# A fourth seven-product quad in nine of the eleven gate/up pairs of a Trainium2 encoder kernel

**Profiler page.** The page is one execution under the profiler, slowest core; times in us unless marked ns, Lnnn a source line. Parts: engine busy times, 40 slices in busy tenths (PEclk is TensorE's granted clock), DMA queues, the critical chain, the costliest instruction groups (busy, mean ns, idle before and its releaser), DMA issues.

```text
span 2175.0 us, 27428 instructions
## 1 busy us (share of the span) xinstructions
PE 2164.2 (100%) x10475; PEld 1807.4 (83%) x10475; DVE 1727.3 (79%) x2055; ACT 1202.1 (55%) x1650; POOL 211.3 (10%) x248
## 2 busy tenths in 40 slices
PE   9999999999999999999999999999999999999998
PEld 7888888888888888888888888888888888888886
DVE  6776676888888887887866667768888888888887
ACT  6445554655556555555544555546655555555554
POOL 0031120100000000000001311200000000000000
PEclk9999999999999999999999999999999999999999
DMA  9654445756775676666666544557567667756674
GB/s 345 211 175 173 173 170 179 224 189 205 248 223 189 216 244 195 223 210 219 223 212 203 178 164 165 181 176 224 189 225 238 195 197 248 227 184 214 226 218 179
DMA packets 131843, 449.93 MB, mean 207 GB/s; under 512 B 15105, under 2 KB 15745, under 8 KB 131329
## 3 DMA queue, kind: packets, MB, share of 16 engines
q1 hardware_dynamic: 115344, 416.40, 54.2%
q0 software_dynamic: 15072, 28.84, 7.8%
q10 hardware_dynamic: 1296, 2.94, 0.4%
HBM read 441.84 MB, written 2.10 MB: 204 GB/s over the span
## 4 chain that ended last, share of the span: by engine, by line
PE 98%; DVE 1%; ACT 1%; POOL 0%; issue 0%; DMA 0%; ACTq 0%; DVEq 0%
PE bank L1646 18%; PE bank L1648 18%; PE bank L1647 18%; PE bank L1620 14%; PE bank L1658 7%; PE bank L1660 7%; PE bank L1659 7%; PE bank L1623 7%; PE bank L1811 1%; PE bank L1770 1%; PE bank L1793 1%; PE bank L1749 0%; POOL o_rms L559 0%; PE bank L1779 0%; ACT whi L627 0%
## 5 line engine op out<-in xcount | busy, mean ns | idle before, releaser
L627 ACT ACTIVATE whi<-raw 128x1024 fp32r<-128x1024 f32 x592 | 621.5, 1060 | 448.6 <-PE bank L1648 258.7
L1012 DVE TENSOR_TENSOR wlo<-raw,whi 128x1024 fp32r<-128x1024 f32 x592 | 719.0, 1231 | 159.1 <-ACT whi L627 147.8
L633 ACT ACTIVATE whi<-raw 128x1024 fp32r<-128x1024 f32 x376 | 346.5, 948 | 251.3 <-PE bank L1648 161.3
L1019 DVE TENSOR_TENSOR wlo<-raw,whi 128x1024 fp32r<-128x1024 f32 x376 | 396.6, 1088 | 97.0 <-ACT whi L633 93.9
L1620 PE MATMUL bank<-xg,whi 128*128 128x512 f32 x1280 | 406.8, 399 | 0.9 <-DVE wlo L1231 0.9
L1646 PE MATMUL bank<-whi,xg 128*128 128x512 f32 x1024 | 402.7, 393 | 0.0
L1648 PE MATMUL bank<-whi,xg 128*128 128x512 f32 x1024 | 399.1, 390 | 0.0
L1647 PE MATMUL bank<-wlo,xg 128*128 128x512 f32 x1024 | 398.9, 390 | 0.0
L1623 PEld LDWEIGHTS bank<-xg,wlo 128*128 128x128 f32 x1280 | 240.4, 188 | 56.9
L1623 PE MATMUL bank<-xg,wlo 128*128 128x256 f32 x1280 | 252.1, 278 | 0.0
L1648 PEld LDWEIGHTS bank<-whi,xg 128*128 128x128 f32 x1024 | 192.2, 188 | 40.2
(11 more groups left out here) (158 smaller groups left out, 2769.0 us busy)
## 6 DMA issues: line engine op xcount, KB each, us to landing
raw<-w_gu_dram SPq DMA_DIRECT2D x352, 512.0 KB, 5.9
raw<-w_in_dram SPq DMA_DIRECT2D x188, 512.0 KB, 4.5
raw<-w_down_dram SPq DMA_DIRECT2D x176, 512.0 KB, 4.9
raw<-w_out_dram SPq DMA_DIRECT2D x64, 512.0 KB, 4.4
raw<-w_gu_dram POOLq DMA_DIRECT2D x64, 256.0 KB, 6.7
raw<-w_down_dram POOLq DMA_DIRECT2D x30, 256.0 KB, 4.2
swapped<-qk POOLq DMA_DIRECT2D x32, 128.0 KB, 2.7
x_t<-x_t_dram SPq DMA_DIRECT2D x8, 256.0 KB, 6.4
```

Source lines behind the costliest of these rows:

```text
L627: act.activation(whi[:, blk.slot(k)], raw[:, slot, half * UNIT_KT:(half + 1) * UNIT_KT, :], ACT.Copy).then_inc(hi_ready, 1)
L633: act.activation(whi[:, quad.slot(n), 0:tiles.stop - tiles.start], raw[:, quad.raw(), tiles, :], ACT.Copy).then_inc(hi_ready, 1)
L1012: dve.tensor_tensor(wlo[:, blk.slot(k)], raw[:, slot, half * UNIT_KT:(half + 1) * UNIT_KT, :], lo_bits(whi[:, blk.slot(k)]), ALU.subtract) ...
L1019: dve.tensor_tensor(wlo[:, quad.slot(n), into], raw[:, quad.raw(), tiles, :], lo_bits(whi[:, quad.slot(n), into]), ALU.subtract).then_inc( ...
```

**Timings so far.**

- time, median of 3: 2177.03 us (2176.74 to 2177.07)
- profiled execution: its time, its span: 2176.82 us, 2175.0 us
- TensorE busy: 2164.2 us, 100% of the span
- VectorE busy: 1727.3 us, 79%
- ScalarE busy: 1202.1 us, 55%
- GpSimd busy: 211.3 us, 10%
- granted TensorE clock: 0.999 of full speed

**Reference program.**

```python
D_MODEL, SEQ, DEPTH = 2048, 256, 2
D_FF = -(-8 * D_MODEL // (3 * 256)) * 256          # 5632
for l in range(DEPTH):
    ...                                             # mixer, x = x + ... @ w_out[l]
    h = rmsnorm(x, norm_ffn[l])
    x = x + (jax.nn.silu(h @ w_gate[l]) * (h @ w_up[l])) @ w_down[l]
return rmsnorm(x, norm_final)
```

**Modification.** Pairs 1 to 9 of each layer (`GU_FOURS`, 18 pairs in all) take four quads and eight plain units instead of three and ten. Their order is new on all engines: the quads' first and second parts alternate with plain units, which stood in a row before. The places of `raw` are now given by a plan of their own (`load_four`), with a wait for each load. The second pair of `ev` tiles is used by odd blocks, so SiLU and the hidden product write in place and the wait between them is gone. The buffer for the quads' token forms grows from three to four. The first and the last pair keep their quads, and the last takes over a new order of head work. All low parts are made by VectorE, as before.

```diff
+GU_FOUR_ORDER = [("left", 4), ("right", 4), ("first", 0), ("first", 1), ("left", 5), ("second", 0), ("first", 2),
+                 ("right", 5), ("second", 1), ("first", 3), ("left", 6), ("second", 2), ("right", 6), ("second", 3),
+                 ("left", 7), ("right", 7)]
+GU_FOURS = range(1, NGU // 2 - 1)
...
+        a, b, c, d = plan.rotation
+        place_of_units(4, a)
+        place_of_quad(0, b)
+        place_of_quad(1, c)
+        place_of_units(5, d)
+        place_of_quad(2, a)
+        self.blocks[0].load[6] = Load(plan, d, 0, whole=False)
+        place_of_quad(3, b)
+        self.blocks[1].load[6] = Load(plan, d, 1, whole=False)
+        place_of_units(7, c)
+        plan.rotation = [a, d, b, c]
...
         @block.vector
...
+            def gu_four(pair, prior):
+
+                left, right = pair.blocks
+                q0, q1, q2, q3 = (pair.quads[k] for k in range(4))
+                layer, before = prior.layer, [b.i for b in prior.blocks]
+                split(left, 4, 5)
+                gates_ups(prior, 0, 1)
+                gates_ups(prior, 1, 0)
+                gates_ups(prior, 1, 1)
+                hidden_products(layer, before[0], 0)
+                hidden_products(layer, before[0], 1)
+                split(right, 4, 5)
+                split_quad(q0, 0, slice(0, 2))
+                hidden_products(layer, before[1], 0)
+                hidden_products(layer, before[1], 1)
+                split_quad(q0, 1, slice(2, 3))
+                hidden_low(layer, before[0])
+                first_sum(q0)
+                first_parts(q1)
+                other_sums(q0)
+                split(left, 5, 6)
+                hidden_low(layer, before[1])
+                first_sum(q1)
+                second_parts(q0)
+                first_parts(q2)
+                other_sums(q1)
+                split(right, 5, 6)
+                second_parts(q1)
+                first_sum(q2)
+                first_parts(q3)
+                other_sums(q2)
+                split(left, 6, 7)
+                second_parts(q2)
+                first_sum(q3)
+                split(right, 6, 7)
+                other_sums(q3)
+                second_parts(q3)
+                split(left, 7, 8)
+                split(right, 7, 8)
+                gu_fold(pair)
+                gates_ups(pair, 0, 0)
...
         @block.tensor
...
+            def gu_four(pair):
+                left, right = pair.blocks
+                q0, q1, q2, q3 = (pair.quads[k] for k in range(4))
+                plain(left, 4)
+                turn_hidden(pair.layer, 2 * pair.i - 2)
+                plain(right, 4)
+                turn_hidden(pair.layer, 2 * pair.i - 1)
+                first_products(q0)
+                first_products(q1)
+                plain(left, 5)
+                second_products(q0)
+                first_products(q2)
+                plain(right, 5)
+                second_products(q1)
+                first_products(q3)
+                plain(left, 6)
+                second_products(q2)
+                plain(right, 6)
+                second_products(q3)
+                plain(left, 7)
+                plain(right, 7)
```

More of the change, by code:

```diff
@@ L94, with __init__ @@
 N_CONST = C_SUB + DEPTH
+class Load:
+    def __init__(self, plan, place, half, whole=True):
+        self.place, self.half = place, half
+        prior = plan.at_place[place]
+        self.before = [prior[h] for h in ((0, 1) if whole else (half,)) if prior[h] is not None]
+        if whole and half == 1:
+            self.before = []
+        self.landed = 16 if prior[half] is None else prior[half].landed + 16
+        prior[half] = self
+        self.last = None
 class Block:
@@ L116, in raw @@
     def raw(self, k):
-        return self.load[k] // 2 % NRAW, self.load[k] % 2
+        return self.load[k].place, self.load[k].half
     def landed(self, k):
-        return 16 * (self.load[k] // 2 // NRAW + 1)
+        return self.load[k].landed
     def bank(self, j):
@@ L138, in raw @@
     def raw(self):
-        return self.load // 2 % NRAW
+        return self.loads[0].place
     def landed(self):
-        return 16 * (self.load // 2 // NRAW + 1)
+        assert self.loads[0].landed == self.loads[1].landed
+        return self.loads[0].landed
 FOLD_STEPS = {"gu": 3, "down": 6}
@@ L157, in __init__ @@
         self.quads = {}
+        self.fours = order is GU_FOUR_ORDER
+        self.quad_loads = {}
+        if self.fours:
+            self.load_four(plan)
         for part, k in order:
@@ L162, in __init__ @@
                 plan.quads += 1
-                q.load = plan.loads
-                plan.loads += 2
+                q.loads = self.quad_loads[k] if self.fours else plan.next_place()
                 plan.places[q.raw()] += 1
@@ L168, in __init__ @@
                 q = self.quads[k]
-                q.split += [plan.split_unit(q.load), plan.split_unit(q.load)]
+                q.split += [plan.split_unit(q.loads), plan.split_unit(q.loads)]
             else:
@@ L173, in __init__, with load_four, place_of_units, place_of_quad @@
         self.sums_taken = plan.taken[max(q.split[-1] for q in self.quads.values())][1]
+    def load_four(self, plan):
+        def place_of_units(k, place):
+            for half, block in enumerate(self.blocks):
+                block.load[k] = Load(plan, place, half)
+        def place_of_quad(k, place):
+            self.quad_loads[k] = [Load(plan, place, 0), Load(plan, place, 1)]
+        a, b, c, d = plan.rotation
[9 more added lines that the diff above has]
+        plan.rotation = [a, d, b, c]
 class Plan:
     def __init__(self):
-        self.loads = self.tiles = self.lows = self.units_taken = self.quads = self.pair_count = self.fold_steps = 0
+        self.tiles = self.lows = self.units_taken = self.quads = self.pair_count = self.fold_steps = 0
         self.taken = []
-        self.last_split = {}
+        self.rotation, self.half_load = list(range(NRAW)), None
+        self.at_place = [[None, None] for _ in range(NRAW)]
         self.places = [0] * NRAW
@@ L203, in __init__ @@
                         if name == "gu":
-                            pair = Pair(self, i // 2, made[-2:], GU_LAST_ORDER if i == NGU - 1 else GU_ORDER)
+                            pair = Pair(self, i // 2, made[-2:], GU_FOUR_ORDER if i // 2 in GU_FOURS
+                                        else GU_LAST_ORDER if i == NGU - 1 else GU_ORDER)
                         else:
@@ L209, in __init__, with split_unit @@
                         self.blocks.append(pair)
-    def split_unit(self, load, block=None, last=False):
+    def split_unit(self, loads, block=None, last=False):
         if last:
@@ L216, in split_unit, with next_place @@
             self.taken.append(("unit", self.units_taken))
-        self.last_split[load // 2] = len(self.taken) - 1
-        return len(self.taken) - 1
+        n = len(self.taken) - 1
+        for load in loads:
+            load.last = n
+        return n
+    def next_place(self):
+        place = self.rotation.pop(0)
+        self.rotation.append(place)
+        return [Load(self, place, 0), Load(self, place, 1)]
     def unit(self, block, k):
@@ L222, in unit @@
             block.first_unit = k
-        block.load[k] = self.loads
-        self.loads += 1
-        block.split[k] = self.split_unit(block.load[k], block, k == block.units - 1)
+        if k not in block.load:
+            if self.half_load is None:
+                block.load[k], self.half_load = self.next_place()
+            else:
+                block.load[k], self.half_load = self.half_load, None
+        block.split[k] = self.split_unit([block.load[k]], block, k == block.units - 1)
 def build_program(nc, x, x_t_d, w_in, w_out, w_gu, w_down, consts_d, lambdas_d, tables_d, ident_d, gain_d, out):
@@ L431, in cols_of, with wait_for_split @@
         return slice(COLS * c, COLS * (c + 1))
+    def wait_for_split(engine, n):
+        engine.wait_ge(weights_ready, n + 1)
     def batch_number(layer, name, b=0):
@@ L470, in _, with place_free @@
                        "gu": (w_gu, 0), "down": (w_down, 0)}
-            def place_free(number):
-                if number >= NRAW:
-                    sp.wait_ge(weights_ready, plan.last_split[number - NRAW] + 1)
+            def place_free(loading):
+                for n in sorted({prior.last for prior in loading.before}):
+                    wait_for_split(sp, n)
             def load(blk, k):
[L478 to L481, removed]
+                loading = blk.load[k]
+                place, half = loading.place, loading.half
+                place_free(loading)
                 src, first = sources[blk.name]
@@ L484, in load @@
                 t = OUT_ORDER[t] if blk.name == "out" else t
-                sp.dma_start(raw[:, slot, UNIT_KT * half:UNIT_KT * (half + 1), :],
-                             src[blk.layer, first + blk.i, :, t:t + UNIT_KT, :]).then_inc(raw_landed[slot][half], 16)
```

(102 more changed lines are left out.)

9 lines of the change are left out of this document (1 added, 8 removed).

**Forecast.** TensorE was taken to bound the kernel where the change acts: 18 pairs saving 0.67 us each, 12.0 us, would give 2165 us; TensorE's waits give back 4 to 7 us, so 2170 us was likeliest, range 2163 to 2186.

**Outcome.** Change in run time: +0.29%.

The kernel with the change took 2183.25 us (2182.73 to 2183.72, 9 runs) against 2177.02 us before, a ratio of 1.0029 (95% interval 1.0018 to 1.0039). The forecast was 2170 us.

The account below looks back on a forecast made before the run.

Parts of the forecast that it names:

- TensorE bounds the pair, and a fourth quad saves 0.67 us of it: Changed pairs: three fewer TensorE steps of 0.223 us save 0.67 us a pair, 12.0 us over 18 pairs.
- VectorE goes to about 41.0 us a pair, with about 0.9 us of idle time left: Changed pairs: VectorE's work rises from 37.2 to about 41.0 us, its idle time shrinks from 5.4 to about 0.9.
- TensorE waits 0.2 to 0.4 us in each changed pair: Dense start of each changed pair, behind the fold: TensorE waits for VectorE, giving back 4 to 7 of 12 us.
- a walk through that stretch: Start of a pair, by instruction durations: VectorE ends some tenths of a microsecond behind TensorE, up to 0.67 us.
- The sum over the pair: Whole changed pair: about 41.0 us of VectorE work against 41.9 us of TensorE work.
- The other side: Changed pairs: VectorE's 41.0 us plus 2 us of waits make 43.0, 0.45 more than before; 2185 us; slower had chance 0.22.

**Why the prediction was wrong.**

**The main cause.** The fourth quad does save TensorE time, but in the steady changed pairs TensorE then loses 1.07 us waiting for VectorE, more than the 0.75 us saved. It waits because of a serial stretch at the start of each pair: the end of the last quad, ScalarE's copy of the sum (0.61 us), then VectorE's fold (which puts the quads' sums together), gates, hidden products and splits (which make the low parts of the weights), 16 us without a gap, up to the split of the third of the eight plain units, left 5. With about 2 us a pair of VectorE's low parts left out of this stretch (the early cut: the splits of left 4 and right 4 shortened), a pair took 41.80 us instead of 42.87, TensorE waited no more, and the kernel took 2165.27 us. With as much left out behind it (the late cut: left 6 and right 6 shortened), the pair stayed at 42.88 us and the kernel at 2183.00 us.

**TensorE bounds the pair, and a fourth quad saves 0.67 us of it: right.** The kernel before took 42.55 us a pair without a wait. The early cut shows the changed pair without a wait, 41.80 us. That is 0.75 us a pair and 13.5 us over 18 pairs, where 12.0 had been forecast. Three matmuls account for 0.68 us of it, at the 0.227 us at which matmuls follow each other in a quad without a wait; the other 0.07 us were not traced.

**VectorE goes to about 41.0 us a pair, with about 0.9 us of idle time left: nearly right.** It was 40.4 us busy; 2.5 us a pair stayed idle, since the pair also took longer (42.87 us, not 41.9).

**TensorE waits 0.2 to 0.4 us in each changed pair: the step that failed.** The term was mis-sized; it is 42.87 - 41.80 = 1.07 us. The place was named rightly, the dense start of the pair behind the fold. Its price came from a walk through that stretch that gave some tenths of a microsecond, 0.67 us at most, and was then put below that bound; the walk isn't written out, so which of its steps was too short stays open. The sum over the pair that stood beside it (41.0 us of VectorE against 41.9 of TensorE) couldn't show the wait: VectorE's longest idle time, 1.2 us, lies behind left 5, and idle time there shortens nothing, as the late cut shows. Nor was a price named for the restart after a wait. TensorE's records show only 0.24 and 0.17 us of idle time at the two waits, but the step into right 4 took 0.84 us instead of 0.36 in the early cut, and that into left 5 0.55 us instead of 0.23. With the longer steps right behind them, and 0.1 us at left 4 where no idle time is recorded, the steps at these three units make up the 1.07 us but for a few hundredths.

**The other side, that VectorE becomes the limit, with waits of 2 us for the fold and for high parts on top of its 41.0 us, so 43.0 us a pair and 2185 us: the time was nearly right, the mechanism only half.** That sum, VectorE's total with its waits, isn't the limit, as the late cut shows; that it came so close to 42.87 us was in part luck. Of the two waits that were to come back, the fold's counted: with the split of the next pair's left 4 put into the 0.97 us in which the fold waits for the copied sum, and nothing left out, most pairs took 42.05 us and the kernel 2170.76 us. The wait for the last quad's high part, the longest that VectorE has in a pair (1.2 us), lies where VectorE is ahead. That this wait costs nothing was argued from its place and not tested: putting that quad's second sum earlier only moved it on to the next unit, and most pairs stayed at 42.87 us.

The Trainium skill's "Perfetto Trace Analysis" (Identifying the Most-Contended Engine) reads the limiting engine from occupancy, and has VectorE's as a fair measure of how near it is to its roofline. VectorE's 94% here (323.01 of 342.98 us) would name it, but the late cut took it to 90% (307.30 of 343.02 us) and the kernel's time stayed the same; the measurement decides, and the order of the work was the limit.

**What the forecast left out: the forms.** The forecast's sum had no term for them. The fourth quad needs its token forms (the sums and differences of token tiles that it multiplies), so a batch of them, which VectorE makes during the output projection, doubled. TensorE waited there once a layer, a step of 0.84 us for one of 0.23, and the events behind it came 0.75 us later: 1.5 us in all. With the forms of the fourth quad left out of that batch the step was 0.23 us again, and the kernel was 4.68 us slower than before the change instead of 6.23.

**The account.** 18 x 0.75 = 13.5 us saved; 16 x 1.07 = 17.1 us of waits, since the first changed pair of each layer follows an unchanged one and shows neither wait; 1.5 us for the forms. That makes 5.1 us slower, against 6.2 measured. About 1 us remains, and its cause is open. Half of it lies ahead of the first fold of layer 0: even with the fourth quad's forms left out, its second step started at 420.5 us, against 420.0 before the change.

**What to carry to other kernels.**

When one engine gets near the other's time, don't compare their sums over a round: find the longest circle of waits that runs once through the round (here last product, copy, fold, gates, splits, next product) and add up the work on it, engine by engine. Here work outside the circle cost nothing, and work on it cost time for as long as the circle was longer than TensorE's own work: about 2 us less of VectorE's work in each pair were worth 18 us of the kernel's time in one place and nothing in another. A cut of the same size in two places is a cheap test for this, and a cheap cure was to put ready work into a wait that lies on the circle.

**What the runs showed of the hardware.**

The records of idle time understate what a wait costs TensorE. Over 16 waits from 470 to 800 us the list of waits has

```profile
PE bank L1785 <- DVE wlo L1117: 3.4, 16, 0.3
```

which is 0.43 us a pair, while the distance from one pair to the next shows 1.07 us. With the split of the next pair's left 4 put ahead of the fold, the list over the same stretch has almost nothing left, and yet most pairs took 42.05 us where a pair without waits takes 41.80:

```profile
PE bank L1791 <- DVE wlo L1120: 0.3, 2, 0.2
```

So the price of a wait was read from the steps from one matmul to the next, or from the distance between events that recur.

VectorE's records overlap: splits of 1.22 us follow each other at 1.14 us. The durations agree with the Trainium skill's "VectorE: DVE Perf Modes" (the section on the TRN2 errata), which has (N + 151) cycles at 0.96 GHz for a float32 add of two tensors, by which, as an estimate, 1,024 elements take 1.22 us and 512 take 0.69. The trace, whose splits are float32 subtractions of two tensors, has 1.22 and 0.68 to 0.69. The step of 1.14 us is shorter, and it is the steps that add up to the length of a stretch without gaps.
